# Second block's up projection with x stationary, and its results turned to channel rows by DMA in two 16-bit planes

## The diff under test

The second block's up projection takes the by-token form (`chunk_N`, banks 4 and 5 for the gate chunk, 2 and 3 for the value chunk). ACT evicts each chunk with the norm factors as per-token scales (two activations of 128 x 512), which replaces the copy, the addition, the multiplication and the row of factors. Each chunk then goes through POOL's two plane copies, four DMA transposes and POOL's two copies back into ffn_pad: two turns in a step of 16 units instead of the layers' one, and 22 in all. The loads of the third unit of each chunk wait for the planes, and the transposes stand behind that load: the gate chunk's in the next step's first chunk, the value chunk's in its second. ACT's last tap waits for POOL's second pair of copies; it stands after the split of unit 18 for the gate chunk (before that of 19), and after 26 for the value chunk (before 27). DVE's taps stand at the same places, with one split between the two of a chunk. HT's split of step j-1 stands in step j, after the splits 12 and 13. SP's program for the phase is written out step by step instead of looped. The layers compute as before.

```diff
+        ffn_tok = scr(20480, NT, 512)
+        ffn_words = flat(ffn_tok).bitcast(U16).rearrange("p (t n w) -> p t n w", t=NT, w=2)
+        ffn_planes = scr(21504, 1024).bitcast(U16).rearrange("p (w t n) -> p w t n", w=2, t=NT)
+        pad_words = T1[:, :].bitcast(U16).rearrange("p (n s w) -> p n s w", n=4, w=2)[:, :, 2:2 + S, :]
...
-        def hidden_turn(queue):
+        def turn_planes(queue, planes):
 
             for w in range(2):
                 for t in range(NT):
-                    queue.dma_start_transpose(plane_chan[:, w, :, t * P:(t + 1) * P], plane_tok[:, w, t, :]).then_inc(s_turned, 16)
+                    queue.dma_start_transpose(plane_chan[:, w, :, t * P:(t + 1) * P], planes[:, w, t, :]).then_inc(s_turned, 16)
...
-            def load(q, i, src, width, also=None):
+            def load(q, i, src, width, turn=None):
 
                 sp.wait_ge(s_lo, 4 * q + i + 1)
-                if also:
-                    also()
+                if turn:
+                    sp.wait_ge(s_words, turn[0])
                 dst = WS[:, i % RING, :]
                 if width:
                     dst = dst.rearrange("p (k n) -> p k n", n=width)
                 sp.dma_start(dst, src).then_inc(s_stage[i % RING], 16)
-
-            def chunk512(q, w, c, first=False, beside=None):
+                if turn:
+                    turn_planes(sp, turn[1])
+
+            def chunk512(q, w, c, first=False, turn=None):
 
                 for i in range(8):
-                    if beside and i == 3:
-                        hidden_turn(sp)
                     load(q, i, w[2 * i * P:(2 * i + 2) * P, c].rearrange("(k p) n -> p k n", p=P), CHUNK,
-                         beside if i == 2 else None)
+                         turn if i == 2 else None)
...
-                chunk512(q + 4 * j + 2, a["ffn_up_2"][0], bass.ds(j * CHUNK + FF, CHUNK))
+
+            def ffn_loads(j, turns=(None, None)):
+                chunk512(q + 4 * j, a["ffn_up_2"][0], bass.ds(j * CHUNK, CHUNK), turn=turns[0])
+                chunk512(q + 4 * j + 2, a["ffn_up_2"][0], bass.ds(j * CHUNK + FF, CHUNK), turn=turns[1])
+
+            ffn_loads(0)
+            for j in range(1, 11):
+                ffn_loads(j, ((WF + 4 * j - 3, ffn_planes), (WF + 4 * j - 1, ffn_planes)))
             q += U_UP // 4
-            down_proj(q, a["ffn_down_2"][0])
+            down_proj(q, a["ffn_down_2"][0], {0: (WF + 41, ffn_planes), 2: (WF + 43, ffn_planes)})
...
+        def ffn2_act(act, split, splits, product_done, q):
+
+            def evict(qj, j, g):
+                product_done(qj, 8 * g + 7)
+                for t in range(NT):
+                    ins = act.activation(ffn_tok[:, t, :], PS[:, (4, 2)[g] + t, :], ACT.Copy, scale=rinv[:, t:t + 1])
+                ins.then_inc(s_freeN, 1)
+
+            def middle_tap(j, g):
+                act.wait_ge(s_words, WF + 4 * j + 2 * g + 2)
+                act.wait_ge(s_cj, j + 1)
+                for n in range(4):
+                    ins = act.activation(f3((T2, T3)[g])[:, n, :], ffn_pad[:, n, 2:2 + S], ACT.Identity, scale=conv_j[:, 2, g, n:n + 1],
+                                         bias=conv_j[:, 3, g, n:n + 1])
+                ins.then_inc(s_tap, 1)
+
+            def front(qj, j):
+                evict(qj, j, 0)
+                splits(qj, 12, 14)
+
+            def back(qj, j):
+                splits(qj, 14, 19)
+                middle_tap(j, 0)
+                split(qj, 19)
+                evict(qj, j, 1)
+                splits(qj, 20, 22)
+                act.wait_ge(s_fc, 2 * j + 1)
+                act.activation(f3(T2), f3(T2), ACT.Gelu_apprx_tanh).then_inc(s_act, 1)
+                splits(qj, 22, 27)
+                middle_tap(j, 1)
+                split(qj, 27)
+
+            splits(q, 8, 12)
+            act.wait_ge(s_rinv, 2 * (2 * LB + 2))
+            front(q, 0)
+            back(q, 0)
+            with act.Fori(1, 11) as j:
                 qj = q + 4 * j
...
+                front(qj, j)
+                ffn_high(act, j - 1)
+                back(qj, j)
+
+        def ffn_high(act, j):
+
+            act.wait_ge(s_h, 11 * LB + j + 1)
+            act.activation(HT[:, bass.ds(4 * j, 4), 0, :], f3(T3), ACT.Copy).then_inc(s_hh, 1)
...
-            copy_scale(2 * LB + 1)
             q += U_OUT // 4
-            ffn2_act(act, splits, evac_low, q)
-            act.wait_ge(s_h, 11 * LB + 11)
+            ffn2_act(act, split, splits, product_done, q)
+            q += U_UP // 4
+            splits(q, 12, 14)
+            ffn_high(act, 10)
             load_post_weight(a["post_ffn_norm_2"])
-            q += U_UP // 4
-            wide_phase(q, 2 * LB + 1, FKT, 8, last=True, bank=last_bank)
+            wide_phase(q, 2 * LB + 1, FKT, 14, last=True, bank=last_bank)
...
+        def ffn2_dve(dve, split, splits, q):
+
+            def front(qj, j):
+                for k in range(4):
+                    for half in range(2):
+                        ins = dve.tensor_copy(conv_j[:, k, half, :], PR[:, bass.ds(4 * j + (F_CW + 88 * k + 44 * half), 4)])
+                ins.then_inc(s_cj, 1)
+                splits(qj, 12, 14)
+
+            def taps(qj, j, g, after):
+                dve.wait_ge(s_tap, 2 * j + g + 1)
+                for k in range(2):
+                    if k:
+                        dve.wait_ge(s_scv, 12 + 2 * j + g + 1)
+                    for n in range(4):
+                        ins = dve.scalar_tensor_tensor(out=f3((T2, T3)[g])[:, n, :], in0=ffn_pad[:, n, k:k + S],
+                                                       scalar=conv_j[:, k, g, n:n + 1], in1=f3((T2, T3)[g])[:, n, :],
+                                                       op0=ALU.mult, op1=ALU.add)
+                    ins.then_inc(s_fc if k else s_scv, 1)
+                    if k == 0:
+                        split(qj, after)
+
+            def back(qj, j):
+                splits(qj, 14, 19)
+                taps(qj, j, 0, 19)
+                splits(qj, 20, 27)
+                taps(qj, j, 1, 27)
                 dve.wait_ge(s_act, 11 * LB + j + 1)
                 dve.wait_ge(s_fc, 2 * j + 2)
                 dve.tensor_tensor(f3(T3), f3(T3), f3(T2), ALU.mult).then_inc(s_h, 1)
...
+
+            dve.memset(ffn_pad[:, :, 0:2], 0.0)
+            splits(q, 8, 12)
+            front(q, 0)
+            back(q, 0)
+            with dve.Fori(1, 11) as j:
+                qj = q + 4 * j
+                front(qj, j)
+                ffn_low(dve, j - 1)
+                back(qj, j)
+
+        def ffn_low(dve, j):
+
+            dve.wait_ge(s_hh, 11 * LB + j + 1)
+            dve.tensor_tensor(HT[:, bass.ds(4 * j, 4), 1, :], f3(T3), HT[:, bass.ds(4 * j, 4), 0, :].bitcast(F32),
+                              ALU.subtract).then_inc(s_ht, 1)
...
-            ffn2_dve(dve, split, splits, evac, q)
+            ffn2_dve(dve, split, splits, q)
             q += U_UP // 4
-            splits(q, 8, FKT + 4)
+            splits(q, 12, 14)
+            ffn_low(dve, 10)
+            splits(q, 14, FKT + 4)
...
+            for k in range(22):
+                pool.wait_ge(s_freeN, NF + k + 1)
+                for w in range(2):
+                    ins = pool.tensor_copy(ffn_planes[:, w, :, :], ffn_words[:, :, :, w])
+                ins.then_inc(s_words, 1)
+                pool.wait_ge(s_turned, 64 * (11 * DEPTH + k + 1))
+                if k:
+                    pool.wait_ge(s_fc, k)
+                for w in range(2):
+                    ins = pool.tensor_copy(pad_words[:, :, :, w], plane_chan[:, w, :, :])
+                ins.then_inc(s_words, 1)
...
-            def beside(i):
-                x_turn(n, i)
-                if i == 5:
-                    row_of_scales(n)
-
-            pe.wait_ge(s_pn, 6 * (n - 1) + 6)
-            chunk_T(q, 0, 4, x_ready(n), beside)
-            pe.wait_ge(s_scale, 4)
-            chunk_T(q + 2, 0, 0)
+            chunk_N(q, 0, 4, lambda i: x_turn(n, i), x_ready(n))
+            chunk_N(q + 2, 0, 2)
             with pe.Fori(1, 11) as j:
-                pe.wait_ge(s_freeT, TF + 2 * j - 1)
-                chunk_T(q + 4 * j, 0, 4)
-                pe.wait_ge(s_freeT, TF + 2 * j)
-                chunk_T(q + 4 * j + 2, 0, 0)
+                pe.wait_ge(s_freeN, NF + 2 * j - 1)
+                chunk_N(q + 4 * j, 0, 4)
+                pe.wait_ge(s_freeN, NF + 2 * j)
+                chunk_N(q + 4 * j + 2, 0, 2)
+            pe.wait_ge(s_freeN, NF + 21)
             q += U_UP // 4
```

More of the change, by code:

```diff
@@ L298, in build @@
             sem("s_" + n) for n in "ss ss_total rms rinv tr xh xt".split())
-        s_row, s_scale, s_bank, s_scaled = (sem("s_" + n) for n in "row scale bank scaled".split())
-        s_xl, s_freeT, s_freeN = (sem("s_" + n) for n in "xl freeT freeN".split())
+        s_row, s_scale, s_bank = (sem("s_" + n) for n in "row scale bank".split())
+        s_freeT, s_freeN = (sem("s_" + n) for n in "freeT freeN".split())
```

(34 more changed lines are left out.)

85 lines of the change are left out of this document (10 added, 75 removed).

## The program it belongs to

```python
# the two layers of the first block
h = rmsnorm(x, g_pre_ffn[l])
f = (silu(h @ w_gate[l]) * (h @ w_up[l])) @ w_down[l]          # 2048 -> 5632 -> 2048
# the second block
h = rms_norm(x, pre_ffn_norm)
hid = causal_dwconv(h @ up, conv_w, conv_b)                     # 2048 -> 2 x 5632, three taps over the tokens
gate, val = split(hid, 2)
y = (gelu(gate) * val) @ down                                   # 5632 -> 2048
```

## Where the time went without the edit

| | us |
|---|---|
| median of 3 runs | 3291.61 (3291.46 to 3291.86) |
| the profiled execution | 3290.96 |
| its span, first to last instruction | 3289.1 |
| TensorE busy | 3267.8 (99%) |
| DVE busy | 2051.3 (62%) |
| ACT busy | 1649.8 (50%) |
| POOL busy | 143.5 (4%) |

### One profiled run, no edit

One profiled execution on the slowest core, in us unless ns is written; L12 is line 12 of the kernel. 1 busy time (PEld: TensorE's weight loads), 2 busy tenths in 40 slices (PEclk: granted clock), 3 DMA queues, 4 the chain that ended last, 5 costly groups with the idle time before them and its releaser, 6 DMA issues. The chain is left out here.

```text
span 3289.1 us, 45536 instructions
## 1 busy us (share of the span) xinstructions
PE 3267.8 (99%) x16895; PEld 2797.1 (85%) x16895; DVE 2051.3 (62%) x2493; ACT 1649.8 (50%) x2039; POOL 143.5 (4%) x92
## 2 busy tenths in 40 slices
PE   9999999999999999999999999999999999999999
PEld 8888888888888988888888888899898888888887
DVE  6876655555444797665555544477565777777544
ACT  5565544444343556454444434464554656555443
POOL 0000011111000000001111100000000000000000
PEclk9999999999999999999999999999999999999999
DMA  7645677777766654567777776655456566565664
GB/s 231 180 134 172 181 204 205 207 206 206 212 194 194 185 174 135 174 186 201 206 204 206 207 212 197 185 167 154 120 159 195 173 198 188 180 194 185 212 194 162
DMA packets 316924, 615.14 MB, mean 187 GB/s; under 512 B 70040, under 2 KB 72573, under 8 KB 316797
## 3 DMA queue, kind: packets, MB, share of 16 engines
q1 hardware_dynamic: 311821, 603.94, 61.6%
q10 hardware_dynamic: 4976, 9.44, 0.9%
HBM read 599.66 MB, written 2.10 MB: 183 GB/s over the span
## 5 line engine op out<-in xcount | busy, mean ns | idle before, releaser
L1438 DVE TENSOR_TENSOR WL<-WS,WH 128x1024 fp32r<-128x1024 f32 x1120 | 1396.7, 1253 | 1043.1 <-ACT WH L829 1042.1
L829 ACT ACTIVATE WH<-WS 128x1024 fp32r<-128x1024 f32 x1120 | 1176.5, 1059 | 1394.5 <-PE PS L2002 1330.5
L2002 PE MATMUL PS<-WH,XT 128*128 128x512 f32 x4544 | 1395.7, 392 | 0.3 <-ACT XT L850 0.2
L2002 PEld LDWEIGHTS PS<-WH,XT 128*128 128x128 f32 x4544 | 852.6, 188 | 176.6 <-issue 0.7
L2002 PE MATMUL PS<-WL,XT 128*128 128x512 f32 x2272 | 854.9, 389 | 0.0
L2002 PE MATMUL PS<-XT,WH 128*128 128x256 f32 (+1 forms) x3208 | 690.5, 333 | 1.7 <-ACT XT L850 1.3
L2002 PEld LDWEIGHTS PS<-XT,WH 128*128 128x128 f32 x3208 | 538.0, 191 | 49.0 <-ACT PR L883 1.4
L2002 PE MATMUL PS<-WH,HT 128*128 128x512 f32 x2112 | 567.8, 389 | 0.0
L2002 PEld LDWEIGHTS PS<-WL,XT 128*128 128x128 f32 x2272 | 426.8, 188 | 86.8
L2002 PEld LDWEIGHTS PS<-WH,HT 128*128 128x128 f32 x2112 | 396.2, 188 | 82.3 <-DVE WL L1438 0.2
L2002 PE MATMUL PS<-XT,WL 128*128 128x256 f32 x2304 | 451.5, 283 | 0.0
(11 more groups left out here) (276 smaller groups left out, 1166.0 us busy)
## 6 DMA issues: line engine op xcount, KB each, us to landing
WS<-in_w_in_dram SPq DMA_DIRECT2D x232, 512.0 KB, 3.7
WS<-in_w_gate_dram SPq DMA_DIRECT2D x176, 512.0 KB, 4.0
WS<-in_w_up_dram SPq DMA_DIRECT2D x176, 512.0 KB, 3.9
WS<-in_w_down_dram SPq DMA_DIRECT2D x176, 512.0 KB, 4.5
WS<-in_ffn_up_dram SPq DMA_DIRECT2D x176, 512.0 KB, 4.4
WS<-in_w_out_dram SPq DMA_DIRECT2D x96, 512.0 KB, 3.9
WS<-in_ffn_down_dram SPq DMA_DIRECT2D x88, 512.0 KB, 4.4
T<-in_g_post_mix_dram ACTq DMA_DIRECT2D x4, 512.0 KB, 6.3
```

Source lines behind the costliest of these rows:

```text
L829: act.activation(WH[:, i % RING, :], WS[:, i % RING, :], ACT.Copy).then_inc(s_hi, 1)
L1438: dve.tensor_tensor(WL[:, i % RING, :], WS[:, i % RING, :], WH[:, i % RING, :].bitcast(F32), ALU.subtract).then_inc(s_lo, 1)
L2002: return pe.matmul(o, w, r, start=start, stop=stop, skip_group_check=True)
```

## A guess before measuring

TensorE, busy 99%, bounds the kernel. The by-token form saves 13.7 us, a loop 3.1 us a step too long costs 30 over ten steps: 16.3 more than 3290.96, hence 3307.3, with 0.65 for the median 3308; range 3277 to 3328.

## On the chip

Slower: a run takes 0.84% more time than it did.

The changed kernel takes 3319.28 us (median of four executions), the kernel before 3291.59 (3291.46 to 3291.86): 27.7 us more, a ratio of 1.0084, 95% interval 1.0070 to 1.0098. The forecast was 3308 in a range of 3277 to 3328. The profiled execution took 3319.67 with a span of 3317.6.

What follows compares the result with a forecast made beforehand.

Steps and rivals of the forecast that it cites:

- TensorE's part: Second block's up phase: the same columns in 12 matmuls a unit in place of 16, 13.7 us less.
- A ring longer than TensorE's step: Second block's up phase: turns, taps and splits wait on each other in a loop, 46.6 us a step against 43.5.
- DVE's and ACT's part of the ring: From ACT's tap to the split releasing the next turn: 9.93 us gate chunk, 12.96 value chunk, plus 1.56 each.
- the collisions: POOL's plane copies and DVE's taps or splits never run together: 0.78 us of DVE a copy, 1.56 a pair.
- The turn, 10.3 us: From the releasing DVE split's end to ACT's start, through transposes and POOL's copies: 10.3 us, bounds 9.8 and 10.8.
- Twice in a step a wait of one to three us.: Expected sign in the up phase: TensorE waits for WL twice a step, one to three us, released by DVE.
- The whole gain: Rival, chance 0.25: POOL's copies fall into DVE's gaps, the loop takes 42.5 us, under 43.5, total 3278.
- Only splits collide: Rival, chance 0.20: taps run beside POOL's copies, only splits pay; waits 0 to 15 us, total 3286.
- The loads behind the transposes: Rival, chance 0.10: loads issued after the transposes come late; 1 us beyond 6.6 adds 20 us, total 3328 and over.
- the prediction's own sign: ACT's splits of 19 and 27 released by DMA would show loads behind the transposes at work.

## Review

### Why the prediction was right, and where it was off

**TensorE's part, -13.7 us.** Right. The two kernels with ACT's planes have a phase of 481.3, the layers' figure, and gain just that.

**A ring longer than TensorE's step.** Right, and with it that the time goes up. The chain of waits runs as described. Moving the release one unit takes 36 us away with all else left in place, and that no busy share would have told.

**DVE's and ACT's part of the ring, 9.93 and 12.96 us, with 1.56 each for the collisions.** Right: 11.5 and 14.5. The price of a collision had been taken over from the splits; the taps showed it as 3.23 us in place of 1.67, and the dose of none, one, two and four copies confirms 0.78 each. The Trainium skill, SBUF — State Buffer, section "Who interferes with whom", has DVE work with two inputs in SBUF and GpSimd work that reads SBUF exclude each other; by the taps the trace agrees. Both sides pay: DVE 1.56 us for the pair, and POOL's pair takes 2.77 us, where its shortest copies took 1.04 each.

**The turn, 10.3 us.** This term was mis-sized. It took 10.8 and 11.1, so 21.9 a step in place of 20.6, or some 13 us over ten steps; the waits came to 40 where I had 30. The parts: the four transposes land 6.4 us behind their start at 2820.29, as in the layer, but 7.05 behind that at 2842.36. POOL's copies back, 1.34 us each at the least, take 3.59 a pair at 2826.74, since DVE's split at 2827.69 runs beside them. That split is not a late one: ACT's at 2826.59, which feeds it, had waited for TensorE (1.66 us), and the layer's pair met such a split as well and took 3.65. The prediction had seen that a late DVE has more splits in that stretch "in some rounds and fewer in others" and took the middle of its bounds; the layer's own figure, the upper bound of 10.77, would have been nearer. That bound was too low for the value turn. It came from a stretch with one turn a step; that the loads in front of this turn, which come in a bunch, are the reason is argued and not tried. With the measured terms the ring is 21.9 + 11.5 + 14.5 = 47.9, and the trace's step 47.85. The 30 us and these 13 would make 43, and 40 were measured: the first step took only 46.3 us, and TensorE's first long break comes at 2670. A reading was off without a price: POOL's copy of 632.03 does not begin in the middle of a split, but 0.05 us behind the split's start at 631.98.

**"Twice in a step a wait of one to three us."** Half right. TensorE breaks once a step, behind the value chunk's taps, for 2.6 to 2.8 us, and then runs for some eight matmuls at half clock. The half clock is 13.4 of the 40 us. It takes the place of waiting, as far as the rows show: the ring's terms add up to the step without it, and ACT's eviction at 2808.28 has no idle time before it. No run tries that alone, so it stays argued.

**Fit of the total.** The phase accounts for 26.3 of 27.7 us. The second block's phase began at 2546.4 to 2548.6 us in the kernels here, and 0.7 us later in the changed kernel than before. What sets this was not looked into.

**The rivals.** *The whole gain* was possible, though not in this form: it needs the release a unit earlier and at least one plane copy off POOL. *Only splits collide* falls with 3.23 against 1.67 us. *The loads behind the transposes* were not at work in the changed kernel. By the prediction's own sign, ACT's splits of 19 and 27 would have to wait for DMA, and in all 20 turns they start right behind the tap, as at 2832.43 in the trace. The loads that ACT does wait for, 18 times and 2.5 us at the longest, are ahead of the transposes. When the turn is released earlier, loads behind them are late, but with both plane copies off POOL none is.

### What to carry to other kernels

Where a change ties a new round trip into hand-ordered work, add up the closed loop from release to release, with the DMA queue's order, the landing and the copies of helper engines in it, and compare that with the bottleneck engine's step; busy shares of 62% and 8% said nothing here. A copy on POOL was paid for on DVE, 0.78 us each, when both read SBUF at once, so count it in DVE's chain, or put it on an engine with room: ACT did the same copies at no cost once the release stood a unit earlier. In these kernels the transposes of a turn were best kept together, with no load between or beside them. Try the release a unit earlier and later before anything else.

### What the runs showed of the hardware that I had not expected

- Transposes landed late where loads ran next to them. From the last issue to POOL's start it was 1.3 to 2.2 us with four in a row and the loads held back (1.3 at the gate turn shown, 1.9 at the value turn, 2849.41 - 2847.52), 2.5 to 3.7 with a load between the pairs, and 4.3 to 8.9 with ACT issuing them while SP kept loading.
- After a break of 2.6 to 2.8 us TensorE's matmuls start some 0.43 us apart in place of 0.227, the 1.2 GHz level, and the granted clock of the stretch is 0.97. In the kernel with one plane copy, whose breaks are up to 2.03 us from start to start, the clock stays at 0.999 over the span and such starts are all but absent (one, against 64).
- ACT copies a 16-bit plane of 128 x 1024 in 1.04 to 1.06 us, a pair in 2.01, also beside DVE's taps, which stay at 1.67 us. POOL's shortest copy is no slower, 1.04 us, but beside DVE's work its pair takes 2.77 and DVE's taps 3.23 us.
